# A hybrid encoder layer on eight cores: where two weight loads and a history load are issued, and how the last two FFN items are interleaved

### Which function is being tuned?

```python
def encoder_layer(x, conv_buf, s0, mk, mv, lb, w):
    x = x + 0.5 * swiglu(rms_norm(x, w['ffn1_norm']), w['ffn1_w_gate'], w['ffn1_w_up'], w['ffn1_w_down'])
    z = rms_norm(x, w['mix_norm']) @ w['w_in']
    c_val, c_gate, hq, hf, hi, hg = jnp.split(z, SPLITS, axis=-1)
    y_conv, new_buf = conv_group(c_val, c_gate, conv_buf, w['conv_dw'], w['conv_dw_b'],
                                 w['conv_ln_g'], w['conv_ln_b'])
    y_hgrn, new_s = hgrn_group(hq, hf, hi, hg, s0, lb, w['hgrn_norm'])
    x = x + jnp.concatenate([y_conv, y_hgrn], axis=-1) @ w['w_out']
    x = x + mem_attend(rms_norm(x, w['xattn_norm']), mk, mv, w['xattn_wq'], w['xattn_wo'])
    x = x + 0.5 * swiglu(rms_norm(x, w['ffn2_norm']), w['ffn2_w_gate'], w['ffn2_w_up'], w['ffn2_w_down'])
    return x, new_buf, new_s
```

### What was edited?

The loads of `wq` and `wo` are issued inside the slots of the recurrence (after those of u = 2 and u = 6) and no longer ahead of them. The history's loads are issued ahead of the last stores of `x1d` and of the load of `cbB`, and have a semaphore of their own. In the second FFN the last item's four hidden slices are split: two run before the down product of the item before, two after it. The down products wait for each slice as they reach it. The final scalings and squares of the last three items are spread between these pieces, so that three of them, not five, follow the last residual.

```diff
@@ sp
+            w.wait_ge(s_hz, 2)
+            for i in range(2):
+                e.dma_start(out=hist[i][2:32, :], in_=st_conv[i]).then_inc(l_hist, 16)
             w.wait_ge(s_xa, XA)
             e.dma_start(out=x1d[1920:2048, :], in_=xres[:, 15, :]).then_inc(t_x1[4], 16)
             e.dma_start(out=x1d[2048:2112, :], in_=xres[0:64, 16, :]).then_inc(t_x1[4], 16)
             w.wait_ge(s_pd, XA)
             e.dma_start(out=cbB[:], in_=cb_d.partition_broadcast(128)).then_inc(l_ch, 16)
-            w.wait_ge(s_hz, 2)
-            for i in range(2):
-                e.dma_start(out=hist[i][2:32, :], in_=st_conv[i]).then_inc(l_ch, 16)
@@ pool
             w.wait_ge(s_cvu, 20)
-            e.dma_start(out=wq[:], in_=wq_d.rearrange("(k p) f -> p k f", p=128)).then_inc(l_wq, 16)
-            e.dma_start(out=wo[:], in_=wo_d.rearrange("(k p) f -> p k f", p=128)).then_inc(l_wo, 16)
...
                 if u + 5 <= 16:
                     egl_copy(u + 5)
+                if u == 2:
+                    e.dma_start(out=wq[:], in_=wq_d.rearrange("(k p) f -> p k f", p=128)).then_inc(l_wq, 16)
+                if u == 6:
+                    e.dma_start(out=wo[:], in_=wo_d.rearrange("(k p) f -> p k f", p=128)).then_inc(l_wo, 16)
@@ pe, down(i)
-                    w.wait_ge(s_h, p * UA + U[i + 1])
+                    if p == 0 or i < NI - 1:
+                        w.wait_ge(s_h, p * UA + U[i + 1])
...
                             for fi in range(gf):
+                                w.wait_ge(s_h, p * UA + U[i] + fi + 1)
@@ pe, ffn
                 for i in range(NI):
+                    if p == 1 and i == NI - 2:
+                        gate_up(i + 1, (0, 1))
+                        down(i)
+                        gate_up(i + 1, (2, 3))
+                        continue
@@ pe, conv
-                        w.wait_ge(l_ch, 48)
+                        w.wait_ge(l_hist, 32)
@@ act, ffn
+                        if p == 1 and i == NI - 1 and fi in (1, 2):
+                            final_squares(i - 1, (0, 1) if fi == 1 else (2,))
...
-                    if p == 1 and i > 25:
+                    if p == 1 and 25 < i < NI - 1:
                         final_squares(i - 1)
@@ dve, hidden(i)
-                        if p == 1 and i >= 27:
+                        if p == 1 and i >= 27 and (i < NI - 1 or fi < 2):
                             final_scale(i - 2, fi)
+                        if p == 1 and i == NI - 1 and fi >= 2:
+                            final_scale(i - 1, fi - 2)
@@ dve, residual(i)
+                        if p == 1 and i == NI - 2 and t > FT[b][0]:
+                            final_scale(i - 1, t - FT[b][0] + 1)
@@ dve, ffn
                 for i in range(NI):
+                    if p == 1 and i == NI - 2:
+                        hidden(i + 1, (0, 1))
+                        residual(i)
+                        hidden(i + 1, (2, 3))
+                        continue
...
                 if p == 1:
-                    for i in (NI - 2, NI - 1):
-                        for k in range(4):
-                            final_scale(i, k)
+                    final_scale(NI - 2, 2)
+                    final_scale(NI - 1, 0)
+                    final_scale(NI - 1, 1)
@@ dve, conv_evict
-                w.wait_ge(l_ch, 48)
+                w.wait_ge(l_ch, 16)
```

More of the change, by code:

```diff
@@ L254, in build_nc @@
         l_mem = sem("l_mem"); l_wkv = sem("l_wkv"); l_ck = sem("l_ck")
-        l_wl = sem("l_wl"); l_sm = sem("l_sm"); l_ch = sem("l_ch")
+        l_wl = sem("l_wl"); l_sm = sem("l_sm"); l_ch = sem("l_ch"); l_hist = sem("l_hist")
         l_winc = sem("l_winc"); l_ub = [sem("l_ub0"), sem("l_ub1")]; l_ubS = sem("l_ubS")
@@ L759, in ffn, with gate_up @@
                 nb = (NBF1, NBF2)[p]
-                def gate_up(i):
+                def gate_up(i, only=(0, 1, 2, 3)):
                     gi, b = ITEMS[i]
@@ L777, in gate_up @@
                     for fi in range(2 if p == 0 and i < 2 else 0, gf):
+                        if fi not in only:
+                            continue
                         u = p * UA + U[i] + fi
@@ L1437, in ffn, with final_squares @@
                     final_squares(NI - 1)
-            def final_squares(i):
+            def final_squares(i, only=(0, 1, 2, 3)):
                 for k, t in enumerate(FT[ITEMS[i][1]]):
+                    if k not in only:
+                        continue
                     w.wait_ge(s_xa, XA + DN[i] + 2 * k + 2)
@@ L1756, in ffn, with hidden @@
                         scale(t)
-                def hidden(i):
+                def hidden(i, only=(0, 1, 2, 3)):
                     gi, b = ITEMS[i]
```

### Where does the old version spend its time?

The page is one execution under the profiler, slowest core; times in us unless marked ns, Lnnn a source line. Parts: engine busy times, 40 slices in busy tenths (PEclk is TensorE's granted clock), DMA queues, the critical chain, the costliest instruction groups (busy, mean ns, idle before and its releaser), DMA issues.

```text
span 1571.7 us, 26805 instructions; the slowest of 8 cores (1564.0 to 1571.7 us)
## 1 busy us (share of the span) xinstructions
PE 1493.9 (95%) x9396; PEld 787.3 (50%) x9396; DVE 817.3 (52%) x1310; ACT 546.5 (35%) x1079; POOL 189.9 (12%) x309
## 2 busy tenths in 40 slices
PE   7899999999999999988999999988999999999996
PEld 5454454544454556653445444554554545444543
DVE  1453443444456656665777656564543434444457
ACT  3532111111112343565777576565311110111133
POOL 2221000000000121221111121013100000000012
PEclk9999999999999999999999999999999999999998
DMA  9856025336141487236224350047031200450014
GB/s 184 192 103 98 14 42 83 59 73 108 28 68 77 142 170 195 79 81 156 108 94 164 133 147 1 15 55 108 1 68 28 27 14 7 75 81 1 1 57 165
DMA packets 83987, 129.74 MB, mean 83 GB/s; under 512 B 17787, under 2 KB 55547, under 8 KB 82833
## 3 DMA queue, kind: packets, MB, share of 16 engines
q0 software_dynamic: 47248, 52.58, 22.7%
q1 hardware_dynamic: 36609, 75.45, 14.3%
HBM read 143.84 MB, written 34.00 MB: 113 GB/s over the span
## 4 chain that ended last, share of the span: by engine, by line
PE 83%; DVE 5%; DMA 5%; issue 3%; ACT 3%; POOL 1%; SPq 0%; DVEq 0%; POOLq 0%; ACTq 0%
PE ps_ta L785 10%; PE ps_tb L785 9%; PE ps_td L799 9%; PE ps_tc L799 9%; PE ps_tg L828 6%; PE ps_tf L828 6%; PE ps_te L828 6%; PE ps_tT L737 2%; DMA sb_wg_f<-w1g 2%; PE ps_tb L1029 1%; DMA sb_xgH<-xnd 1%; PE ps_ta L1019 1%; PE ps_ta L1242 1%; PE ps_tc L1019 1%; PE ps_tb L1123 1%
## 5 line engine op out<-in xcount | busy, mean ns | idle before, releaser
L1400 ACT ACTIVATE sb_sg_f<-ps_ta 128x512 f32<-128x512 f32 (+2 forms) x110 | 57.4, 522 | 391.0 <-PE ps_ta L785 387.1
L1768 DVE TENSOR_TENSOR sb_hT_f<-sb_sg_f,ps_tc 128x512 bf16<-128x512 f32 (+2 forms) x110 | 65.3, 594 | 227.8 <-PE ps_tc L799 200.2
L1768 DVE TENSOR_TENSOR sb_hT_f<-sb_sg_f,ps_td 128x512 bf16<-128x512 f32 (+2 forms) x110 | 65.3, 593 | 216.9 <-PE ps_td L799 215.9
L785 PE MATMUL ps_ta<-sb_xnT_f,sb_wg_f 128*128 128x512 bf16 (+2 forms) x864 | 171.3, 341 | 2.9 <-DVE sb_xres L2120 1.5
L799 PE MATMUL ps_tc<-sb_xnT_f,sb_wu_f 128*128 128x512 bf16 (+2 forms) x864 | 171.3, 341 | 0.4 <-DVE sb_hT_f L1768 0.4
L785 PE MATMUL ps_tb<-sb_xnT_f,sb_wg_f 128*128 128x512 bf16 (+2 forms) x864 | 171.3, 341 | 0.0
L799 PE MATMUL ps_td<-sb_xnT_f,sb_wu_f 128*128 128x512 bf16 (+2 forms) x864 | 171.3, 341 | 0.0
L1400 ACT ACTIVATE sb_sg_f<-ps_tb 128x512 f32<-128x512 f32 (+2 forms) x110 | 57.3, 521 | 217.3 <-PE ps_tb L785 214.7
L828 PE MATMUL ps_tg<-sb_wd_f,sb_hT_f 128*128 128x512 bf16 x472 | 122.7, 379 | 1.9 <-DVE sb_xres L1809 1.8
L828 PE MATMUL ps_te<-sb_wd_f,sb_hT_f 128*128 128x512 bf16 x468 | 121.9, 379 | 0.9 <-DVE sb_xres L1809 0.5
L828 PE MATMUL ps_tf<-sb_wd_f,sb_hT_f 128*128 128x512 bf16 x468 | 121.8, 379 | 0.8 <-DVE sb_xres L1809 0.5
(11 more groups left out here) (319 smaller groups left out, 1995.3 us busy)
## 6 DMA issues: line engine op xcount, KB each, us to landing
sb_xres<-x1d SPq DMA_DIRECT2D x16, 512.0 KB, 3.4
y_out<-sb_yb SPq DMA_DIRECT2D x16, 512.0 KB, 3.0
x2d<-sb_xres SPq DMA_DIRECT2D x14, 512.0 KB, 2.6
x1d<-sb_xres SPq DMA_DIRECT2D x3, 2048.0 KB, 8.0
sb_xres<-x2d SPq DMA_DIRECT2D x3, 2048.0 KB, 9.7
sb_wd_f<-w1d POOLq DMA_DIRECT2D x5, 1024.0 KB, 11.1
sb_wd_f<-w2d POOLq DMA_DIRECT2D x5, 1024.0 KB, 8.2
sb_xres<-x_in SPq DMA_DIRECT2D x8, 512.0 KB, 12.6
```

The costliest lines, as they stand in the source:

```text
L785: mm = e.matmul(pg[u % 2][:, 0:n], lhsT=wgs[s][:, k, fi * 128:(fi + 1) * 128], rhs=xnT[b][:, k, :], start=(k == 0), stop=(k == KC - 1))
L1400: e.activation(out=sg[u % 2][:, 0:n], in_=pg[u % 2][:, 0:n], func=AF.Silu).then_inc(s_sg, 1)
L1768: e.tensor_tensor(out=hT[i % 2][:, fi, 0:n], in0=sg[u % 2][:, 0:n], in1=pu[u % 2][:, 0:n], op=ALU.mult).then_inc(s_h, 1)
```

### What were the times without the change?

| what | value |
|---|---|
| timed runs, us | 1570.72, 1776.22, 1777.92 |
| the profiled execution's own time | 1573.23 us |
| its span, slowest core (core 3) | 1571.7 us |
| spans of the cores | 1564.0 to 1571.7 us |
| TensorE busy | 1493.9 us, 95% |
| VectorE / ScalarE / GpSimd busy | 817.3 / 546.5 / 189.9 us |
| TensorE's share of the chain that ended last | 83% |
| landing of the four loads of `xgH`, min/median/max | 5.6 / 6.8 / 20.4 us |
| landing of the loads of `wq` and `wo` | 24.0 and 37.2 us |
| memsets ahead of the history's load, start | 541.3 and 541.8 us |
| the two loads of the history, issue | 545.1 and 546.2 us, landing in 7.1 to 14.2 us |

### Did it help?

New time over old: 0.9911, so faster.

The changed kernel takes 1556.8 us (median of 4 runs, 1556.08 to 1558.77), 0.9911 of the time before, 95% interval 0.9891 to 0.993: about 14 us less than 1570.7. The times of before near 1776 us are of disturbed runs, which the ratio leaves out.

The account below looks back on a forecast made before the run. The prediction took TensorE (95% busy) to bound the kernel and summed 1570.7 - 9.2 (stall) - 3.5 (history) - 0.5 (tail) to about 1558 us. It forecast 1558.5 us, range 1553 to 1566.

Parts of the forecast that it names:

- the weights in flight hold the load back, so moving both frees it: Recurrence: sb_xgH's load took about 20 us beside wq and wo; with both issued later it should land near 718.
- The term of 9.2 us for that stall: Recurrence, third load of sb_xgH: 6.59 us of TensorE idle time and some 2.6 us of low clock go.
- The term of 3.5 us for the history: History's loads, going first, should arrive in time; TensorE's 3.7 us wait goes, counted as 3.5 on the slowest core.
- The term of 0.5 us for the tail: Last items: two fewer scalings after the last residual, shorter root step, but down products about 2 us later; 0.5 gained.
- The way to the other side: Slower: wq's 24 us of traffic delays each slot's reloads and stores, interleaved tail costs 5 us; near 1577 us, no own chance.

### Why was the prediction right in its time, and what it had wrong?

The kernel took 1556.8 us, and the forecast was 1558.5 with a range of 1553 to 1566. The text forecast 12 us less; 14 were measured. Its chances, set at a bound of 2%, put 0.95 on no difference, and by that bound there is none; but the ratio of 0.9911 lies with its whole interval (0.9891 to 0.993) below 1, so the outcome is a small gain and not an unchanged time. Saying "within 2%" with that weight hid what the text's own sum said.

**The main cause.** Of the 14 us about 9.6 come from moving the loads of the weights wq and wo out of the way of one load in the recurrence: with that alone the kernel took 1562.0 us, ratio 0.9939 (0.9921 to 0.9957). That load is the third of sb_xgH, the normed activations which the recurrence reads back. Before, it took 20.4 us to land, TensorE stood still for 6.59 us on the slowest core (6.2 to 8.6 over the cores), and the slot took 21.9 us in place of 12.57: 9.3 us. With the weights moved, the load lands in 4.9 to 6.1 us, no core waits, and the slot takes 12.57.

**What failed.** The step that failed is the account of the stall, which named the weights' traffic alone: the runs showed that the loads ahead in SyncE's own queue were needed for it as well, since with both weights left early and those loads put behind sb_xgH the stall was gone too (1562.6 us). Of the terms, the one for the history was mis-sized, 3.5 us for about 1.6 measured, the one for the tail counted 0.5 us for 1.1, and 0.9 us from GpSimd's two DMA issues had no term at all. That the total came out so near is in part luck: on the mean of the cores the recurrence gave 10.2 us where 9.2 were counted, the history 1.8 for 3.5, the tail 1.1 for 0.5, and these errors cancel. The three terms add up to 13.2 us, which gives 1557.5, and the forecast stood 1 us above its own sum without a reason.

**The step "the weights in flight hold the load back, so moving both frees it".** Right in its outcome, wrong in leaving out half of the mechanism. The stall needed two things at once. The weights' traffic was one. The other was the order and the form of what stood ahead in SyncE's own queue: small loads of rstS, and two loads of sb_SS (the sample tokens' starting state), 256 KB each in rows of 512 bytes. With wq and wo left early and only the loads of rstS and SS put behind sb_xgH, the stall was gone as well: 1562.6 us, ratio 0.9942, sb_xgH landing in 9.7 us while wo took 35.3. With everything in its old place but sb_SS read in rows of 2 KB, a quarter of the pieces and the same bytes, the stall shrank to between 0 and 1.5 us and the kernel took 1563.9 us, ratio 0.9946. With only wo moved it took 1561.3 us, ratio 0.993. So three other edits each bring nearly all that moving both weights brought, and the prediction's sentence would have expected nothing of the first two. sb_SS shows the interaction: it landed in a median of 22.5 us beside both weights, 9.3 beside wq alone, and 3.1 with neither, for the same two transfers. The Trainium skill, "DMA: Bandwidth & Descriptors", section "Queues, rings and completion order", says that each DMA engine takes turns among the queues that have work, a packet at a time. By that rule a queue whose packets are small gets the fewest bytes beside one with large ones, and the traces agree (22.5 us at 512-byte rows, 16.0 at 2 KB rows, with wo landing later in return, 40.5 against 37.2 us); the turn-taking itself is inferred, the dependence on the number and size of the pieces is measured.

**The term of 9.2 us for that stall** was 6.59 us of idle time and 2.6 us of slower matmuls behind it (eight in 3.57 us against 1.89, the next eight in 2.83), where the granted clock was 0.50 and then 0.73 on average, after 1.00 ahead of the stall. The slot gives 9.3: right. But the recurrence as a whole gained 10.2 us (229.9 to 219.7, mean of the cores), and the 0.9 us more had no term in the sum. They come from GpSimd's two DMA issues, of wq and wo. These fell inside a group of four small scalings on VectorE, for which TensorE was waiting: 3.27 us with both issues beside it, 2.80 with one, 2.38 with none. The recurrence follows, on the mean of the cores and in kernels without the stall: 220.7 us with both issues there, 220.3 with one, 219.9 with none.

**The term of 3.5 us for the history** (the load of the convolution's first rows for the samples, for which TensorE waited 3.7 us on the slowest core) had the right mechanism, and was too large as a share of the timed value. With that load alone issued earlier, the stretch ahead of its transpose is 15.8 to 15.9 us on all cores, where it was 15.9 to 19.6, but the kernel took 1569.7 us, ratio 0.999 (0.998 to 1.0): about 1.6 us. The metric is the slowest of eight cores. Taking 3.7 us from one core makes another core the slowest. In the profiled run three cores (1, 5 and 6) had no such wait, and the mean of the eight was 1.7 us; in other runs the waits fall on other cores.

**The term of 0.5 us for the tail** measured 1.1 us: the last scaling starts 21.8 us after the last item's first matmul, 22.9 before. With the interleaving alone the ratio was 0.9992 (0.9982 to 1.0002), so only the trace shows this gain, and not the timed value. The reasoning held in its direction: two scalings of 1.28 us fewer follow the last residual, but TensorE's last group starts 1.3 us later (2 had been forecast). Of this, 0.72 us are a wait for a slice that came late, and 0.3 us are longer waits for the residual's VectorE work (1.08 and 0.51 us against 1.31). The step of the root on GpSimd shrank from 3.91 to 1.37 us, since one scaling (1.27 us) now runs beside it and no longer three (3.66 us).

**The way to the other side**, longer slots because of the weights' new places, is not there: wq lands in 21.1 us and wo in 20.5, inside slots that stay at 12.57 us.

The three parts measured alone multiply to 0.9939 x 0.999 x 0.9992 = 0.9921, inside the interval of the whole; no interaction between them is seen beyond the noise.

### What carries over to other kernels?

When a load lands late, look at two things and not one: the large transfers in flight beside it, and what stands ahead of it in its own queue and in how small pieces. The cheapest repair may be to issue a load that nobody needs yet after the urgent one, or to read it in longer rows. A stall that ends a busy stretch of TensorE costs more than its length, here 9.3 us for 6.6, and one that only some of the cores have is worth less than it measures on the slowest.

### What did the runs show of the hardware?

Issuing a DMA from GpSimd slows a VectorE scaling (TENSOR_SCALAR, 16 x 512, f32 to bf16) beside it. One issue of 0.99 us added 0.42 us to the group of four scalings, two added 0.89 us (2.38, 2.80, 3.27 us). Of the 40 cores profiled with both weights issued early, 38 showed 3.27 us and two 3.05. Not all VectorE work is held: in the changed kernel the issue of wq at 732.24 us fell beside three VectorE operations on 128 x 512 elements with two inputs, and they took 0.69, 0.68 and 0.68 us, as without an issue. The Trainium skill, "SBUF — State Buffer", section "Who interferes with whom", says that such a scaling can take the port pair that VectorE shares with GpSimd, and that whoever comes first holds it for the instruction. The traces agree in the direction that matters here, an issue on GpSimd holding VectorE, though for less than the length of the issue.

The other direction is in the tails. A GpSimd operation on 128 x 1 elements takes 0.22 us alone, 3.91 us beside three scalings of VectorE that take 3.66 together, and 1.37 us beside one of 1.27. By the same section of the Trainium skill, a VectorE operation with two inputs in SBUF holds off a GpSimd operation that reads SBUF; the numbers agree, the GpSimd operation ending about when the last of the scalings does.
